# A four-layer decoder trunk on eight cores: rows of all but the first three blocks turned by DMA, border weight chunks re-timed, norm rows of the samples loaded ahead

## The edit

`dma_turn` is set for every step after the third, so blocks 5 of layer 0 and 0, 1 and 5 of layers 1 to 3 (ten blocks, 20 tiles of 128 rows) are turned by DMA. In the last block of a layer GpSimd issues two chunks in place of four, and before the scale of the next block; the two w_out chunks of an odd layer are issued in its first block once the tap layout has landed (the second after that block's successor is turned too), those of layer 2 at the end of the last step of layer 1. The samples' norm rows are loaded into a free row tile, ahead, in place of BIG; the normalised rows are stored at the end of the sample step, and the row tile's next load follows.

```diff
--- before.py
+++ after.py
@@ -72,7 +72,7 @@
         self.tail = kind == "p" and row0 + n == 2048
         self.begins, self.ends = b == 0, b == 8
         self.chunk0 = 8 * l
-        self.dma_turn = b in (2, 3, 4, 6, 7, 8) and si != 2
+        self.dma_turn = si > 2
         self.E = 38 if kind == "s" else 31 + n
         self.RL = 608 if kind == "s" else 31 + n
         self.prev = None
@@ -223,8 +223,6 @@
     STD = BIG[:, 2304:3264].bitcast(BF16)
     SXB = BIG[:, 4856:5888]
     VS = T2[:, 512:1024]
-    GGB = BIG[:, 0:512]
-    GBB = BIG[:, 512:1024]
     RF = RING[:, :, :, :].rearrange("p s k f -> p (s k f)").bitcast(F32)
     PX1 = RF[:, 16384:17468]
     SX1 = RF[:, 17468:18500]
@@ -324,6 +322,7 @@
         return src[st.row0 + 128 * ti:st.row0 + 128 * (ti + 1), :]
 
     TILES = [(st, ti) for st in steps for ti in range(st.nt)]
+    VROWS = {st.q0 + 3: st for st in steps if st.par == 1 and st.kind == "s"}
 
 
     def pe_program(pe):
@@ -1254,7 +1253,7 @@
 
         def load_ahead(st, n):
 
-            if n < 32 and st.nx.dma_turn:
+            if n < 32 and st.nx is not None and st.nx.dma_turn:
                 p.wait_ge(*S.hdma.at((st.nx.si, st.nx.nt - 1)))
             load_chunk(n)
 
@@ -1329,16 +1328,23 @@
                 ln_pow(st.prev)
             post(st.early, 0)
             post(st.early, 1)
+            if st.ends:
+                for c in range(2):
+                    load_chunk(st.chunk0 + NSLOT + c)
             pre(st.nx)
             if st.par == 1:
                 v_scale(st)
-            if st.ends:
-                for c in range(4):
-                    load_chunk(st.chunk0 + NSLOT + c)
+            if st.begins and st.par == 1:
+                p.wait_ge(*S.rv.at(st.si))
+                load_chunk(st.chunk0 + 6)
+                load_ahead(st, st.chunk0 + 7)
             if st.nx is None:
                 ln_pow(st)
             post(st.late, 0)
             post(st.late, 1)
+            if st.ends and st.par == 1:
+                load_ahead(st, st.chunk0 + NSLOT + 2)
+                load_ahead(st, st.chunk0 + NSLOT + 3)
             if st.l == 0 and st.b in (2, 3, 5, 6):
                 load_ahead(st, {2: 8, 3: 9, 5: 10, 6: 11}[st.b])
             if st.l and st.b in (1, 2, 3, 5):
@@ -1351,11 +1357,12 @@
                 p.wait_ge(*S.d.at(st.prev.prev.si))
                 p.dma_start(out=STD, in_=st_d[st.i]).then_inc(*S.xe_in.up(st.si + 3, 16))
             if st.par == 1 and st.kind == "s":
+                rows = xt(st.q0 + 3)
                 p.wait_ge(*S.gbb.at((st.si, "b")))
                 p.wait_ge(*S.vn_a.at(st.si))
-                p.tensor_tensor(out=VS, in0=VS, in1=GGB, op=ALU.mult).then_inc(*S.vs.up((st.si, 0)))
+                p.tensor_tensor(out=VS, in0=VS, in1=rows[:, 0:512], op=ALU.mult).then_inc(*S.vs.up((st.si, 0)))
                 p.wait_ge(*S.vs.at((st.si, 0)))
-                p.tensor_tensor(out=VS, in0=VS, in1=GBB, op=ALU.add).then_inc(*S.vs.up((st.si, 1)))
+                p.tensor_tensor(out=VS, in0=VS, in1=rows[:, 512:1024], op=ALU.add).then_inc(*S.vs.up((st.si, 1)))
             if st.l == 0 and 2 <= st.b <= 5:
                 taps(1, 2 * st.b - 4)
                 taps(1, 2 * st.b - 3)
@@ -1391,6 +1398,11 @@
             for k in range(st.q0, st.q0 + st.nt):
                 if k < 6:
                     x_load(k + 8)
+                elif k >= 8 and k + 6 in VROWS:
+                    sample = VROWS[k + 6]
+                    q.wait_ge(*XOUT[xslot(k)].at(k))
+                    q.dma_start(out=xt(k + 6)[:, 0:512], in_=sgu_ln_g[sample.i]).then_inc(*S.gbb.up((sample.si, "g"), 16))
+                    q.dma_start(out=xt(k + 6)[:, 512:1024], in_=sgu_ln_b[sample.i]).then_inc(*S.gbb.up((sample.si, "b"), 16))
                 elif k >= 8:
                     x_load(k + 6)
 
@@ -1433,9 +1445,6 @@
         def odd(st):
             i = st.i
             RV = BIG[:, :].bitcast(BF16)
-            if st.prev.kind == "s":
-                q.wait_ge(*S.vs.at((st.prev.si, 1)))
-                q.dma_start(out=v_s[i], in_=VS).then_inc(*S.vs_out.up(st.prev.si, 16))
             if st.prev.par == 1:
                 q.wait_ge(*S.pp.at((st.prev.si, "conv")))
             else:
@@ -1459,11 +1468,9 @@
         def after(st):
 
             if st.par == 1 and st.kind == "s":
-                q.wait_ge(*S.pp.at((st.si, "conv")))
-                q.dma_start(out=GGB, in_=sgu_ln_g[st.i]).then_inc(
-                    *S.gbb.up((st.si, "g"), 16))
-                q.dma_start(out=GBB, in_=sgu_ln_b[st.i]).then_inc(
-                    *S.gbb.up((st.si, "b"), 16))
+                q.wait_ge(*S.vs.at((st.si, 1)))
+                q.dma_start(out=v_s[st.i], in_=VS).then_inc(*S.vs_out.up(st.si, 16))
+                x_load(st.q0 + 3)
 
         q.dma_start(out=IDENT[:, :], in_=c_ident).then_inc(*S.c_id.up("all", 16))
         x_load(0)
```

## What the kernel has to compute

```python
def even_layer(x, hist_a, hist_b, start_pos, pre_g, post_g, w_in, w_out, conv_w, pool_w, pool_scale):
    h = rms_norm(x, pre_g)
    z = jnp.einsum("btd,de->bte", h, w_in)
    zb, zc, zh, ga, p, gb = jnp.split(z, 6, axis=-1)
    ya, new_a = short_conv_mixer(zb, zc, zh, ga, hist_a, conv_w)
    yb, new_b = multiscale_pool_mixer(p, gb, hist_b, pool_w, pool_scale, start_pos)
    o = jnp.einsum("bte,ed->btd", jnp.concatenate([ya, yb], axis=-1), w_out)
    return x + rms_norm(o, post_g), new_a, new_b

def odd_layer(x, hist_d, pre_g, post_g, w_in, w_out, ln_g, ln_b, w_s, b_s, dw_w, dw_b, cln_g, cln_b):
    h = rms_norm(x, pre_g)
    z = jnp.einsum("btd,de->bte", h, w_in)
    u, v, gc, za, zb, gd = jnp.split(z, 6, axis=-1)
    yc, vn = chunk_sgu_mixer(u, v, gc, ln_g, ln_b, w_s, b_s)   # vn: LayerNorm(v) * ln_g + ln_b, an output for samples
    yd, new_d = conformer_conv_mixer(za, zb, gd, hist_d, dw_w, dw_b, cln_g, cln_b)  # 31 taps along time
    o = jnp.einsum("bte,ed->btd", jnp.concatenate([yc, yd], axis=-1), w_out)
    return x + rms_norm(o, post_g), new_d, vn
```

## The kernel as it stood

| what | value |
|---|---|
| time, median of 3 (lowest to highest) | 1110.63 us (1110.28 to 1110.72) |
| the profiled execution | 1120.44 us, span 1119.4 us on its slowest core |
| TensorE busy, share | 1069.1 us, 96% |
| VectorE / ScalarE / GpSimd busy | 63% / 39% / 15% |
| granted clock of the cores | 0.993 to 0.998 |
| transposing DMAs | 42; TensorE transposes 208, in 26 tiles |
| tap layout copies (L1449), issue to landing, least / median / most | 2.4 / 2.8 / 13.2 us |
| weight chunks, issue to landing, least / median / most | 10.7 / 20.5 / 70.0 us |
| first border: rows of the next block in HB / first projection on them | 252.1 / 266.5 us |

### Profiler output for the unedited kernel

How to read it: one execution, slowest core, us unless ns; L and a number is a source line. 1 busy time by engine, 2 the same in 40 slices (tenths; PEclk the granted TensorE clock), 3 DMA queues, 4 the chain that set the end, 5 groups by cost and what they waited for, 6 DMA issues and landing times.

```text
span 1119.4 us, 27443 instructions; the slowest of 8 cores (1106.6 to 1119.4 us)
## 1 busy us (share of the span) xinstructions
PE 1069.1 (96%) x10659; PEld 827.8 (74%) x10696; DVE 704.6 (63%) x1044; ACT 437.7 (39%) x726; POOL 172.4 (15%) x340
## 2 busy tenths in 40 slices
PE   2999999999899999999999999999989999989997
PEld 2877778777677777887777777877757877767784
DVE  2758887685555464566587777777734566555546
ACT  3423344332444354433543333333334434534434
POOL 3102121110112112111211112000210111121101
PEclk9999999999999999999999999999989999999999
DMA  9996645539946784635683667533793553543311
GB/s 180 175 190 150 154 144 95 132 115 137 227 99 173 169 222 147 140 95 156 142 149 115 132 162 187 101 111 113 81 215 112 155 122 128 194 109 119 97 68 76
DMA packets 115937, 156.41 MB, mean 140 GB/s; under 512 B 51648, under 2 KB 85312, under 8 KB 115776
## 3 DMA queue, kind: packets, MB, share of 16 engines
q1 hardware_dynamic: 81952, 119.85, 35.1%
q0 software_dynamic: 33856, 34.80, 23.9%
HBM read 115.57 MB, written 40.50 MB: 139 GB/s over the span
## 4 chain that ended last, share of the span: by engine, by line
PE 81%; DMA 10%; issue 2%; DVE 2%; ACT 2%; POOL 1%; SPq 1%; ACTq 0%; DVEq 0%; POOLq 0%
PE U L354 51%; PE U L387 17%; PE U L475 6%; DMA RING<-w_in 4%; PE U L367 4%; DMA BIG<-XEB 2%; DMA BIG<-sgu_ln_b 1%; DMA XT<-y_p 1%; DMA y_p<-XT 1%; PE ML L506 1%; DVE U L897 1%; PE HT L419 1%; DVE XT L900 1%; PE ML L485 1%; PE U L519 1%
## 5 line engine op out<-in xcount | busy, mean ns | idle before, releaser
L354 PE MATMUL U<-H,RING 128*128 128x256 bf16 (+1 forms) x6336 | 675.2, 267 | 6.7 <-DMA RING<-w_in 4.7
L354 PEld LDWEIGHTS U<-H,RING 128*128 128x128 bf16 x6336 | 588.9, 98 | 77.4 <-issue 11.5
L387 PE MATMUL U<-RING,YB 128*128 128x512 bf16 x1007 | 223.2, 379 | 2.3 <-DVE YB L930 0.8
L387 PEld LDWEIGHTS U<-RING,YB 128*128 128x128 bf16 x1024 | 99.8, 98 | 119.3 <-issue 3.4
L619 ACT ACTIVATE T<-U 128x1024 bf16<-128x1024 f32 x67 | 68.4, 1021 | 85.3 <-PE U L387 78.9
L897 DVE TENSOR_TENSOR U<-U,GPOST 128x1024 f32<-128x1024 f32 x64 | 78.7, 1229 | 28.5 <-ACT T L619 28.5
L859 DVE SCALAR_TENSOR_TENSOR HB<-XT,SM,GPRE 128x1024 bf16<-128x1024 f32 x66 | 82.0, 1282 | 22.3 <-POOL SM L1271 14.8
L900 DVE SCALAR_TENSOR_TENSOR XT<-U,SM,XT 128x1024 f32<-128x1024 f32 x62 | 79.6, 1284 | 10.8 <-DVE U L897 10.4
L1268 POOL TENSOR_SCALAR SM<-SM 128x2 f32<-128x2 f32 (+1 forms) x36 | 9.6, 266 | 458.5 <-ACT HB L600 458.5
L600 ACT ACTIVATE HB<-XT 128x1024 bf16<-128x1024 f32 x66 | 69.0, 1048 | 26.6 <-DMA XT<-y_p 17.0
L475 PE MATMUL U<-BIG,WP 128*32 128x256 bf16 (+1 forms) x2304 | 67.3, 277 | 7.7 <-DMA BIG<-XEB 7.7
(11 more groups left out here) (128 smaller groups left out, 911.9 us busy)
## 6 DMA issues: line engine op xcount, KB each, us to landing
y_p<-XT SPq DMA_DIRECT2D x60, 512.0 KB, 3.8
RING<-w_in POOLq DMA_DIRECT2D x24, 1024.0 KB, 17.2
XT<-y_p SPq DMA_DIRECT2D x48, 512.0 KB, 5.3
BIG<-XEB SPq DMA_DIRECT2D x64, 287.0 KB, 2.7
RING<-w_out POOLq DMA_DIRECT2D x8, 1024.0 KB, 43.0
XT<-xp SPq DMA_DIRECT2D x14, 512.0 KB, 8.8
BIG<-XEB SPq DMA_DIRECT2D x8, 608.0 KB, 5.4
GPRE<-norm_pre SPq DMA_DIRECT2D x4, 512.0 KB, 7.0
```

The source lines that it names most:

```text
L354: ins = pe.matmul(u4(st, name)[:, g, :], lhsT=RING[:, slot(st, c), k, g * 128:(g + 1) * 128], rhs=H[:, st.si % 2, k, 0:st.n], start=(k == ...
L387: ins = pe.matmul(un(st, name)[:, hf * 512:(hf + 1) * 512], lhsT=y_in(st)[:, k, ti * 128:(ti + 1) * 128], rhs=RING[:, slot(st, 6 + hf), k, ...
```

## Expected

TensorE, busy 96% of the span, was taken to bound the kernel; gains of 10 + 2 + 7.7 + 6.8 = 26.5 us, less about 2 us at each odd border and 2 us more, left about 20 us: 1090.5 us, range 1083 to 1100.

## Timing with the edit

Run time went up by 2.4%.

The changed kernel takes 1138.96 us (median of 4 runs), the kernel before 1110.68 us; the ratio is 1.0237, interval 1.0218 to 1.0257. It is 2.4% slower, about 26 us by the ratio, where a gain of 20 us was forecast; the two medians lie 28.3 us apart. Ratios and intervals leave out slow runs, in which some cores are granted a lower clock whatever the kernel, so they need not equal the quotient of the medians. The profiled execution took 1138.92 us, with a span of 1137.7 us on core 7. That of the kernel before took 1120.44 us, some 10 us above its median, so the two traces side by side show less of the loss than the times do.

A forecast was written before the change was run, and what follows sets the result against it.

The forecast's parts named there:

- The transposing DMAs land in 3.2 us, and 14 us of slack hide them.: Turned rows, even at the first border: transposing DMAs land in 3.2 us, 14 us before first use, so should be hidden.
- strongest way to the other side: At three borders turns queue behind weight chunks, H about 12 us late; w_out 5 us late twice; about 1130 us; slower 0.05.
- GpSimd waits for the turned rows before the output scales, about 2 us each.: At both odd borders GpSimd's wait before scaling output rows holds the next projection's PSUM unit, giving back about 2 us each.
- 20 turns less give 10 us, the copies of HT 2 us.: On TensorE, 20 of 26 turned tiles removed at 0.50 us each give 10 us; waits for HT copies, say 2 us.
- Two chunks, issued earlier, free the tap layout, 7.7 us.: Borders into layers 1 and 3: two earlier chunks instead of four end most of the conv's 7.7 us tap-layout wait.
- The norm rows give 6.8 us.: After odd layers' sample steps, GpSimd's norm-row wait goes: 5.3 us of TensorE's wait and about 1.5 us behind it.
- The allowance for late w_out chunks: Given back: 2 us for the w_out chunks and for VectorE in the even sample steps.

## Looking back

### Why the prediction was wrong

**The main cause.** At the borders into layers 1 and 3 the turning DMAs start while casting weight chunks of 1 MB are in flight, and land late: 18.8 us (median of the two) at the first border and about 10.6 us one block later, where a turn without a chunk in flight lands in 3.1 us and none of the 42 turns of the kernel before took more than 5.1 us. With the changed kernel's turns all kept, but the border chunks issued only behind the turned rows and GpSimd's output scales made first, the time fell from 1.0237 to 1.0004 of the kernel before. With only blocks 0 and 1 of layers 1 to 3 put back on TensorE it fell to 0.9969. What is shown is that the chunk in flight does it; how chunk and turn share the DMA engines is not. A 4 KB store at the first border took 17.4 us beside the two chunks, 16.5 us beside them with the border's blocks turned by TensorE, and 6.1 us without them, so it is not special to the transpose. The Trainium skill, "DMA: Bandwidth & Descriptors", section "Queues, rings and completion order", says that each DMA engine takes turns between its queues a whole packet at a time. The two kinds of transfer were on different queues here (q0 and q1 of the page), and the small one was still held up, which that alternation allows but no run here isolates.

**The loss has two doors.** TensorE waits for H itself, the turned rows, 5.6 and 3.6 us; and GpSimd, told to hold the second w_out chunk until the next block is turned, waits 13.9 and 13.0 us ahead of the output scales, so TensorE stands 10.8 and 9.9 us for a PSUM unit. The eight cores of the one execution separate the two: TensorE's waits for a PSUM unit were 19.4 to 23.4 us in sum on every core, while its waits for H ran from 0.8 to 9.2 us, with first-border turns that landed in 12.8 to 18.8 us; the core with the latest turns was the slowest. Moving only the scales ahead gave 1.0094; leaving the order and moving only the first w_out chunk behind that turn gave 1.0130. The two fixes overlap: either ends most of the second wait. After each wait the clock is lower. At the first border the bill closes for the slowest core of each trace: 5.6 and 10.8 us of waits, 2.8 us (96 matmuls in 13.45 instead of 10.64 us) and 2.5 us (32 in 6.13 instead of 3.66 us) for the clock are 21.7 us; less 3.3 us of the old tap-layout wait, 1.65 us for the conv behind it (5.35 to 3.70 us) and 2 us for four turns, that is 14.7 us. The trace shows 15.1.

**"The transposing DMAs land in 3.2 us, and 14 us of slack hide them."** This step failed: at the borders into layers 1 and 3 the turns landed in up to 19.3 and 17.1 us. The median came from turns that the kernel before had kept clear of chunks: its chunks inside a layer are issued only once the next block is turned. At a border the turns start 6 us behind the second of two chunks (244.77 and 250.79 us); at the border into layer 2, where they start 12 us behind it (546.89 and 558.58 us), they landed in 6.5 us and TensorE did not wait for them. The prediction's own strongest way to the other side, turns held up behind the chunks with H 12 us late at three borders and an end of about 1130 us, was the right mechanism, rated at one in twenty. It came at two borders and 5.6 and 3.6 us late; the rest came through GpSimd, so its nearness to the measured time is in part luck.

**"GpSimd waits for the turned rows before the output scales, about 2 us each."** The path was right and the size wrong by five times, 10.8 and 9.9 us and about 2.5 us of clock each: the 2 us assumed a turn of 3.2 us, with the first w_out chunk issued just before it. With that chunk behind the turn it was 3.7 us each.

**"20 turns less give 10 us, the copies of HT 2 us."** 0.50 us is what one turn holds TensorE, and it can be won only where no other wait ends later. The kernel with only the eight tiles of blocks 5 moved to DMA, together with the re-timed chunks and norm rows, takes 0.9969 of before, and the norm rows alone 0.9970. In the sample step of layer 2 VectorE sets the pace: TensorE waited there 1.0 and 0.8 us before, and 4.0 us without the turns, so there they had filled a gap. For the other blocks no run separates the turns from the chunks.

**"Two chunks, issued earlier, free the tap layout, 7.7 us."** The mechanism held: the waits at the two odd borders are gone, and 2.0 us came at the end of layer 1. The time did not follow: as just said, the kernel with these chunks and without the border turns is no faster than the norm rows alone. It wins at the first odd border (68.4 us for the two steps, 72.0 to 75.5 before) and takes 3.7 us more than the kernel with the norm rows alone between there and layer 3 (median of the cores, step 15 to 27); why is open. **"The norm rows give 6.8 us."** The mechanism held, the wait behind GpSimd fell from 5.3 to 0.7 us; but in time the norm rows alone gave 0.3%, 3.3 us (interval 0.1 to 0.5%), half of the 6.8. The 5.3 us were those of one core; the median of the eight was 3.3 us. The allowance for late w_out chunks was not needed in the changed kernel; it was when all chunks stood behind the turns (8.2 us).

### What to carry to other kernels

A median of "issue to landing" is the median of the places where that transfer stands now. Before work goes from an engine with a fixed price to a DMA, look up what is in flight at each new place, and take the landing times of other small transfers there: at the first border the tap copies took 9.6 to 11.9 us and a 4 KB store 15.5 us before the change. And a wait put into an in-order engine to protect a transfer holds back all that stands behind it: urgent small work goes first, bulk loads last, and the bulk then has its own price (with every border chunk behind the turned rows TensorE waited 8.2 us for w_out). A wait read on the slowest core is one core's wait; the other seven say how much of it belongs to the kernel.

### What the runs showed of the hardware

A late transposing DMA also holds its issuing queue. The line of the turns after (issue time least/median/most in ns, first and last start us):

```profile
L1420 SPq DMA_TRANSPOSE H<-HB x62: 1217/1257/14070, 91.7 to 1076.9; - x62
```

An issue of 1257 ns in the median took 14070 ns at the border, so the stores behind it in SyncE's order were late as well: the output rows of this border were issued at 266.7 us and not at 259.1. The Trainium skill, "Advanced Engine Details and Errata", section "X-Bar Transpose (TRN2)", says that transposing DMAs are as fast as plain ones. The trace is in line with it: a turn of 256 KB landed in 3.1 us at the least, plain transfers of 256 KB in 2.1 to 5.2 us (medians by kind). Beside the chunks both kinds are held up: the 30 KB and the 4 KB store took 14.7 and 17.4 us beside the 18.8 us of the turns.

```profile
H<-HB SPq DMA_TRANSPOSE x2, 18.8
pb_p<-BIG SPq DMA_DIRECT2D x1, 30.0 KB, 14.7
ca_p<-BIG SPq DMA_DIRECT2D x1, 4.0 KB, 17.4
```

These are the issues of the kernel after from 236 to 262 us. That the border costs 15.1 us in layer 1 and 8.5 in layer 3 is mostly the choice of core: by the medians of the eight cores it is about 9.5 and 7.5 us, with turns that land in 18.8 and 13.1 us (median of two each) on the core shown. The 3.3 us that TensorE waited in the first block of layer 3 when the borders' blocks were turned by TensorE again, for which the profile names no releaser, stay open.
